# Attention on TensorE: the values product of a step put ahead of the transposes of the next unit

## The chip, the cores and the metric

The kernel runs on one core of one Trainium2 chip, in one launch. The metric is the device time of that core in microseconds (us), smaller is better. TensorE (PE) multiplies, VectorE (DVE) and ScalarE (ACT) work on the results, GpSimd (POOL) takes a little element work, and SyncE's queue (SP) issues the weight loads.

## The reference, cut to what matters

A model of two blocks on 256 tokens of width 1024. The first block has two kinds of causal attention, a cross-attention to a memory of 256 tokens and sixteen experts; the second has two layers, each with three kinds of attention beside a convolution, and a wide feed-forward part. All the attentions that the change touches have the same form:

```python
logits = einsum('bhqd,bhkd->bhqk', q, k) * scale (+ bias, + mask)
p = softmax(logits, axis=-1)          # rows: 128 queries; 128 to 512 keys
out = einsum('bhqk,bhkd->bhqd', p.astype(v.dtype), v)
# the second block's differential attention:
w = (p[:, :, 0] - lam * p[:, :, 1]).astype(v.dtype)
out = einsum('bhqk,bkhd->bqhd', w, v)
```

The probabilities `p` come out with queries on the partitions; the product with the values needs keys there, so each block of 128x128 probabilities is transposed on PE first.

## The kernel before, in words

Nearly all of the time goes into weight products in split precision: ACT rounds a loaded weight tile (L790), DVE takes the rest (L802), PE multiplies three times (L813 to L815). The order of the work of every engine is written out by hand; an engine does its instructions in that order and waits on semaphores between.

Four stages are attention: the FoX heads (`fox_units`, 8 units), cross-attention (`cross_units`, 8 units), and the mixing stage of each layer of the second block (`mix_units[0]`, 32 units; `mix_units[1]`, 16 units). A unit is one tile of 128 queries for one or two heads. Its score matrices are its "subs", its probability matrices after normalising are its "parts". In a mixing stage the units come in groups: C (differential attention, two score matrices but one part for each unit, and values only in every second unit, for two units together, `now`), A (window attention with a sink), D (neighbourhood attention). Layer 0 has C, A, D for the context and C, A, D for the tokens, layer 1 has C, A, D for the tokens.

Each engine walks the same steps i, with the units at different stages:

- PE, `pe_attention`, L1330: scores S(i) of unit i (L1341, extra terms L1346); what is left of a turn of the modulation sums (L962); transposes T(i-2) of the unit two older (L1358); the values product PV(i-3) of the unit three older (L1375); then `fill(i)`, products for the modulation (L947) and, in the mixing stages, parts of two norms (L1654, L1665, L1707, L1723, L1733).
- ACT, `act_attention`, L1379: copies of the transposed parts of unit i-2 out of PSUM (L1388), exponentials of unit i (L1397), and after the last unit of a group the group's output (`act_group_out`, L1461, L1465 or L1469); then its own fill, in which weight roundings L790 can lie.
- DVE, `dve_attention`, L1408: row maximum of unit i (L1416), the low half of a group's output (L1426), normalising of unit i-1 (L1434, L1438 or L1442 and L1444); then its fill, in which L802 can lie.

What each waits for: S(i) waits for the exponentials that last used its score banks (L1339; four banks, three in cross-attention). T waits for its normalised probabilities (`probs_ready`, L1354) and for the ACT copy of the part two older, which frees one of the two PSUM banks that transposes go to (L1356). PV waits for the ACT copy of its own unit's transposed parts (`pT_ready`, L1364) and, in the first unit of a group, for the output of the group before, which lies in the same PSUM bank (L1365 to L1369): for ACT's copy of it and, after A, D and cross, for DVE's low half too. Between C and A, A and D, and D and C there is such an edge: five in the mixing stage of layer 0, two in that of layer 1. ACT writes a group's output only after its exponentials of that step (L1402 to L1405).

```python
                pe_ada_turn_left(pe, i - 2)
                if 2 <= i < len(units) + 2:
                    ...
                        pe.wait_ge(*probs_ready.at(p["p"]))
                        if p["p"] >= 2:
                            pe.wait_ge(*pT_ready.at(p["p"] - 2))
                    ...
                if i >= 3 and units[i - 3]["now"]:
                    ...
                    pe.wait_ge(*pT_ready.at(unit["now"][-1]["p"]))
                    if g["no"] >= g["banks"]:
                        pe.wait_ge(*act_out.at(("group", emptied)))
```

Of the kernel before, what the change touches and what calls it, by code (L numbers as in the profile page):

```python
# [15 lines left out]
P = 128  # L16
# [231 lines left out]
def mixer_program(nc, a, out, counts):  # L248
# [39 lines left out]
    with ExitStack() as ctx:  # L288
# [3 lines left out]
        def signal(name):  # L292
            return Signal(ctx, nc, name, counts)
# [48 lines left out]
        bank = [ctx.enter_context(nc.psum_tensor(f"bank{i}", [P, 512], F32)) for i in range(4)]  # L342
# [3 lines left out]
        def const(name):  # L346
            off, n = CONST_AT[name]
            v = cst[:, off:off + n]
            return v.broadcast_to([P, P]) if n == 1 else v
# [5 lines left out]
        ident = const("ident")  # L355
# [89 lines left out]
        probs_ready = signal("probs_ready")  # L445
        probs_turned = signal("probs_turned")
        pT_ready = signal("pT_ready")
# [71 lines left out]
        def scores(qk, nk, extra=()):  # L519
            return dict(qk=qk, nk=nk, extra=extra)  # L520

        def part(sub, o, vals, lam=None):
            return dict(sub=sub, pv=[(o, vals)], lam=lam)
# [12 lines left out]
        def out_at(g, h, t):  # L536
            return bank[g["bank"]][head_rows(h), ((h % 4) // 2) * S + t * P:((h % 4) // 2) * S + t * P + P]

        fox_units, cross_units, mix_units = [], [], [[], []]
        for h in range(0, FOX_H, 2):  # L540
            if h % 4 == 0:
                g = group(("fox", h // 4))
            for t in range(ST):
                nk = (t + 1) * P
                subs, parts = [], []
# [8 lines left out]
        for h in range(X_HEADS):  # L554
            g = group(("cross", h), 2)
            for t in range(ST):
                s = scores([(xq[:, 2 * h + c, t * P:(t + 1) * P], xk[:, 2 * h + c, :]) for c in range(2)], S)
                pv = [(bank[g["bank"]][:, c * S + t * P:c * S + t * P + P],
                       [xv[:, b, (2 * h + c) * P:(2 * h + c + 1) * P] for b in range(ST)]) for c in range(2)]
                parts = [dict(sub=0, pv=pv, lam=None)]  # L560
                cross_units.append(dict(subs=[s], parts=parts, now=parts, group=("cross", h), last=t == 1))
        for l in range(LAYERS):
            for stream in MIX_STREAMS[l]:
                lo = stream * S
                nk = 2 * S - lo
# [3 lines left out]
                for h in range(0, 4, 2):  # L569
                    for t in range(ST):  # L570
                        waiting = []
                        for x in (h, h + 1):
                            subs = []
# [3 lines left out]
                            parts = [part(0, out_at(g, x, t), [vc2[:, b, x * HD:(x + 1) * HD] for b in blocks], l)]  # L577
# [4 lines left out]
                for pair in ((0, 3), (1, 2)):  # L582
                    for t in range(ST):
                        subs, parts = [], []
                        for i, h in enumerate(pair):
                            kv = slice((h // 2) * HD, (h // 2) * HD + HD)
                            extra = []
                            if stream == 0:
# [5 lines left out]
                                                 last=pair == (1, 2) and t == 1,  # L594
                                                 sink=slice(l * 4 + pair[0], l * 4 + pair[1] + 1, step)))
                g = group(("D", l, stream))
                for h in range(0, 4, 2):
                    for t in range(ST):
                        subs, parts = [], []
                        for x in (h, h + 1):  # L600
                            extra = []
                            if stream == 0:
# [4 lines left out]
                                                 last=h == 2 and t == 1))  # L607
# [16 lines left out]
        prob = lambda s: work[:, (s % NP_) * 512:(s % NP_) * 512 + 512]  # L624
# [330 lines left out]
        def pe_ada_turn_left(pe, last=0):  # L955

            while ada_turn_left and ada_turn_left[0][1] <= last:
                b, _ = ada_turn_left.pop(0)
                pe.wait_ge(*ada_copied.at(b))
                for m in range(2):  # L960
                    o = ada_columns(b)[:, m, :]
                    last = pe.matmul(o, ada_sums[:, m * P:(m + 1) * P], const("pick")[:, 0:o.shape[-1]], start=True, stop=True)  # L962
                last.then_inc(*ada_turned.mark(b))
# [366 lines left out]
        def pe_attention(pe, units, fill):  # L1330

            ring, first = score_ring(units[0]), units[0]["s"][0]
            for i in range(len(units) + 3):
                if i < len(units):
                    unit = units[i]
                    for n in range(len(unit["subs"][0]["qk"])):
                        for s, sc in zip(unit["s"], unit["subs"]):
                            if n == 0 and s - first >= ring:
                                pe.wait_ge(*exp_ready.at(s - ring))  # L1339
                            q, k = sc["qk"][n]  # L1340
                            last = pe.matmul(score_bank(unit, s)[:, 0:sc["nk"]], q, k, start=n == 0,  # L1341
                                             stop=n == len(sc["qk"]) - 1)
                    for n in range(len(unit["subs"][0]["extra"])):
                        for s, sc in zip(unit["s"], unit["subs"]):
                            left, right, c0, width = sc["extra"][n]
                            last = pe.matmul(score_bank(unit, s)[:, c0:c0 + width], left, right, start=False, stop=True,  # L1346
                                             skip_group_check=True)
                    last.then_inc(*scores_ready.mark(unit["u"]))
                pe_ada_turn_left(pe, i - 2)
                if 2 <= i < len(units) + 2:  # L1350
                    unit = units[i - 2]
                    nb = unit["subs"][0]["nk"] // P
                    for p in unit["parts"]:
                        pe.wait_ge(*probs_ready.at(p["p"]))  # L1354
                        if p["p"] >= 2:
                            pe.wait_ge(*pT_ready.at(p["p"] - 2))  # L1356
                        for b in range(nb):
                            last = pe.transpose(bank[2 + p["p"] % 2][:, b * P:(b + 1) * P],  # L1358
                                                prob(p["s"])[:, b * P:(b + 1) * P], ident)
                        last.then_inc(*probs_turned.mark(p["p"]))  # L1360
                if i >= 3 and units[i - 3]["now"]:
                    unit = units[i - 3]
                    g = groups[unit["group"]]
                    pe.wait_ge(*pT_ready.at(unit["now"][-1]["p"]))  # L1364
                    if g["no"] >= g["banks"]:  # L1365
                        emptied = by_no[g["no"] - g["banks"]]
                        pe.wait_ge(*act_out.at(("group", emptied)))
                        if emptied[0] in ("cross", "A", "D"):
                            pe.wait_ge(*dve_out.at(("group", emptied)))  # L1369
                    for n in range(len(unit["now"][0]["pv"])):  # L1370
                        nb = len(unit["now"][0]["pv"][n][1])
                        for b in range(nb):
                            for p in unit["now"]:
                                o, vals = p["pv"][n]
                                last = pe.matmul(o, vals[b], by_block(p["p"])[:, b, :], start=b == 0, stop=b == nb - 1)  # L1375
                    last.then_inc(*pv_done.mark(unit["u"]))
                fill(i)

        def act_attention(act, units, fill=lambda i: None):  # L1379
# [1381 lines left out]
        def _(pe):  # L2761
# [22 lines left out]
            pe.wait_ge(*dve_misc.at("forget"))  # L2784
            pe.wait_ge(*dve_misc.at("cond"))
            pe_attention(pe, fox_units, lambda i: pe_ada(pe, ada_planned("fox", i), i))
            pe.wait_ge(*act_out.at(("group", ("fox", 1))))
            pe.wait_ge(*exp_ready.at(fox_units[-1]["s"][-1]))
# [12 lines left out]
            for j in range(4):  # L2801
# [3 lines left out]
                if j == 2:  # L2805
                    pe_norm(pe, ("n1", 0, 1))
            pe.wait_ge(*dve_out.at(("xq", 3)))
            pe_attention(pe, cross_units, lambda i: pe_ada(pe, ada_planned("cross", i), i))
            def crossed(c):
                if c in (0, KC - 2):  # L2810
# [46 lines left out]
            for l in range(LAYERS):  # L2857
# [22 lines left out]
                def fill(i, l=l):  # L2880
# [3 lines left out]
                    pe_ada(pe, ada_planned(("mix", l), i), i)  # L2884

                pe_attention(pe, mix_units[l], fill)
                for step in range(len(mix_units[l]) + 3, 60):
                    run_plan(l, "pe")(pe, step)
# [451 lines left out]
```

## Time and profile before

| what | value |
|---|---|
| median of 3 runs | 1552.23 us (1548.89 to 1556.24) |
| the profiled execution | 1556.07 us, its span 1554.4 us |
| PE busy | 1503.7 us, 97% of the span |
| DVE, ACT busy | 886.2 us (57%), 709.7 us (46%) |
| HBM read over the span | 239.71 MB, 155 GB/s |

How to read the rows further down. A row of the timeline gives the start and the busy time in us, the engine, the line, the operation, what it writes and reads, how many instructions were merged into it, and in brackets how long the engine had been idle before, and what released it. A row of the windows gives a stretch, its length, and for each engine busy time and count of instructions, then the TensorE clock that was granted as a share of the full one, the busy share of the DMA engines, and GB/s. A row of the waits gives the instructions that waited, what they waited for, and total us, times, and the longest one.

### The profile page before, as it was taken

Reading aid. Unit: us, or ns where it says so; the run is one execution under the profiler, and the core shown is the slowest. Engines: PE = TensorE matmul, PEld = TensorE weight load, DVE = VectorE, ACT = ScalarE, POOL = GpSimd, SP = SyncE. Lnnn points to the kernel's source line nnn. Section 1 sums busy time; section 2 is a strip of 40 time slices with the busy share of each in tenths; the row PEclk is TensorE's granted clock in tenths of the full one; section 3 lists DMA queues with packets and bytes.
Section 4 is the critical chain, followed back from the end, with each engine's and each line's share of the span. In section 5 each row is a group of like instructions: output and inputs, shape, how many; then the busy total and the mean of one; then the engine's idle time right before and its main releaser. Section 6 shows DMA issues by size and latency. Waiting matters only on the chain.

```text
span 1554.4 us, 23591 instructions
## 1 busy us (share of the span) xinstructions
PE 1503.7 (97%) x9895; PEld 1271.4 (82%) x9895; DVE 886.2 (57%) x1249; ACT 709.7 (46%) x1069; POOL 133.6 (9%) x157
## 2 busy tenths in 40 slices
PE   7999999999999999998999999999999998999998
PEld 6986997968887788656778888888879966899998
DVE  5633656567777759878263332333257858555554
ACT  5536554446666454567333212212236457443434
POOL 3002000010000126301200000000002400000000
PEclk9999999999999999989999999999999999999999
DMA  9478558599999353501523332323263350555552
GB/s 308 143 242 274 163 177 264 182 293 268 277 294 302 84 163 108 163 1 6 131 82 115 102 101 89 108 82 102 80 184 122 109 163 1 164 183 174 186 176 68
DMA packets 228945, 242.28 MB, mean 156 GB/s; under 512 B 13096, under 2 KB 222472, under 8 KB 228712
## 3 DMA queue, kind: packets, MB, share of 16 engines
q1 hardware_dynamic: 226704, 238.19, 47.9%
q0 software_dynamic: 1600, 2.37, 2.4%
q8 instruction: 78, 1.28, 0.4%
q10 hardware_dynamic: 536, 0.22, 0.1%
q14 instruction: 27, 0.22, 0.1%
HBM read 239.71 MB, written 1.05 MB: 155 GB/s over the span
## 4 chain that ended last, share of the span: by engine, by line
PE 87%; DVE 6%; ACT 2%; DMA 2%; issue 1%; SPq 1%; DVEq 0%; ACTq 0%
PE bank L813 18%; PE bank L814 18%; PE bank L815 18%; PE score_banks L1341 3%; PE bank L1998 2%; PE bank L2005 2%; PE bank L1375 2%; PE bank L2001 2%; PE bank L912 2%; DVE small L1416 1%; PE bank L913 1%; PE bank L914 1%; PE score_banks L947 1%; PE bank L1358 1%; PE bank L839 1%; PE bank L838 1%
## 5 line engine op out<-in xcount | busy, mean ns | idle before, releaser
L802 DVE TENSOR_TENSOR w_lo<-raw,w_hi 128x2048 fp32r<-128x2048 f32 (+1 forms) x143 | 324.4, 2269 | 215.5 <-ACT w_hi L790 214.7
L813 PE MATMUL bank<-xn_hi,w_hi 128*128 128x256 f32 (+1 forms) x1216 | 401.4, 330 | 2.2 <-DVE w_lo L802 1.1
L815 PE MATMUL bank<-xn_hi,w_lo 128*128 128x256 f32 (+1 forms) x1216 | 398.4, 328 | 0.0
L814 PE MATMUL bank<-xn_lo,w_hi 128*128 128x256 f32 (+1 forms) x1216 | 398.4, 328 | 0.0
L790 ACT ACTIVATE w_hi<-raw 128x2048 fp32r<-128x2048 f32 (+1 forms) x143 | 269.6, 1886 | 126.4 <-PE bank L815 76.8
L813 PEld LDWEIGHTS bank<-xn_hi,w_hi 128*128 128x128 f32 x1216 | 231.2, 190 | 24.2 <-issue 1.8
L815 PEld LDWEIGHTS bank<-xn_hi,w_lo 128*128 128x128 f32 x1216 | 231.2, 190 | 20.1
L814 PEld LDWEIGHTS bank<-xn_lo,w_hi 128*128 128x128 f32 x1216 | 231.2, 190 | 19.8
L1845 DVE SCALAR_TENSOR_TENSOR xT<-bank,mod,xT 128x256 f32<-128x256 f32 x96 | 40.6, 478 | 119.7 <-PE bank L815 97.9
L813 PE MATMUL bank<-hid_hi,w_hi 128*128 128x256 f32 (+1 forms) x328 | 107.7, 328 | 0.6 <-DVE hid_lo L1106 0.6
L814 PE MATMUL bank<-hid_lo,w_hi 128*128 128x256 f32 (+1 forms) x328 | 106.8, 326 | 0.0
L815 PE MATMUL bank<-hid_hi,w_lo 128*128 128x256 f32 (+1 forms) x328 | 106.8, 326 | 0.0
L1416 DVE TENSOR_REDUCE small<-score_banks 128x2 f32<-128x1024 f32 (+3 forms) x64 | 57.9, 904 | 68.3 <-PE score_banks L1341 34.2
L1828 ACT ACTIVATE proj<-bank 128x512 f32<-128x512 f32 (+1 forms) x60 | 31.4, 557 | 126.9 <-PE bank L815 113.0
L1904 ACT ACTIVATE hid_hi<-work 128x1024 fp32r<-128x1024 f32 (+1 forms) x22 | 18.6, 846 | 141.8 <-DVE work L1920 141.8
L1397 ACT ACTIVATE work<-score_banks,small 128x512 f32<-128x512 f32 (+2 forms) x120 | 68.9, 585 | 18.6 <-DVE small L1416 11.5
L1625 POOL TENSOR_TENSOR proj<-proj 128x512 f32<-128x512 f32 (+1 forms) x60 | 71.1, 1185 | 56.9 <-ACT proj L1615 53.7
L813 PE MATMUL bank<-w_hi,xn_hi 128*128 128x256 f32 x256 | 73.2, 286 | 0.0
L814 PE MATMUL bank<-w_lo,xn_hi 128*128 128x256 f32 x256 | 72.4, 283 | 0.0
L815 PE MATMUL bank<-w_hi,xn_lo 128*128 128x256 f32 x256 | 72.4, 283 | 0.0
L813 PEld LDWEIGHTS bank<-hid_hi,w_hi 128*128 128x128 f32 x328 | 62.4, 190 | 7.0 <-issue 1.0
L815 PEld LDWEIGHTS bank<-hid_hi,w_lo 128*128 128x128 f32 x328 | 62.4, 190 | 5.2
(468 smaller groups left out, 2658.8 us busy)
## 6 DMA issues: line engine op xcount, KB each, us to landing
raw<-in_w_ada SPq DMA_DIRECT2D x48, 1024.0 KB, 5.6
raw<-in_w_in SPq DMA_DIRECT2D x30, 1024.0 KB, 6.4
raw<-in_w_gate SPq DMA_DIRECT2D x22, 1024.0 KB, 5.3
raw<-in_w_up SPq DMA_DIRECT2D x22, 1024.0 KB, 5.4
raw<-in_w_exp_down SPq DMA_DIRECT2D x16, 1024.0 KB, 7.6
raw<-in_w_down SPq DMA_DIRECT2D x16, 1024.0 KB, 5.4
raw<-in_w_out SPq DMA_DIRECT2D x12, 1024.0 KB, 6.1
raw<-in_w_exp_up SPq DMA_DIRECT2D x12, 1024.0 KB, 8.9
```

The costliest lines, as they stand in the source:

```text
L790: act.activation(high_half(name), raw[:, raw_slot[r], 0:k * cols], ACT.Copy)\
L802: dve.tensor_tensor(w_lo[:, raw_slot[r], 0:k * cols], raw[:, raw_slot[r], 0:k * cols], high_half(name).bitcast(F32), ALU.subtract)\
L813: pe.matmul(o, s_hi, m_hi, start=i == 0, stop=False)
L814: pe.matmul(o, s_hi, m_lo, start=False, stop=False)
L815: last = pe.matmul(o, s_lo, m_hi, start=False, stop=i == n - 1)
L912: pe.matmul(o, hi[:, c, cs], xn_hi[:, c, ts], start=first, stop=False, skip_group_check=True)
L1341: last = pe.matmul(score_bank(unit, s)[:, 0:sc["nk"]], q, k, start=n == 0, stop=n == len(sc["qk"]) - 1)
L1397: last = act.activation(prob(s)[:, 0:nk], score_bank(unit, s)[:, 0:nk], ACT.Exp, bias=nmax(s), accum_out=rsum(s))
L1416: ins = dve.tensor_reduce(nmax(s0, n), src, AX.X, ALU.max, negate=True)
L1625: pool.tensor_tensor(acc(1), acc(1), term(l, k), ALU.add).then_inc(*term_added.mark((l, k)))
L1828: last = act.activation(dst, src, ACT.Copy, scale=scale)
L1845: last = dve.scalar_tensor_tensor(out=x, in0=src, scalar=mod[:, name[1], g, s:s + 1], in1=x, op0=ALU.mult, op1=ALU.add)
```

## The change

In each step of `pe_attention` the block that multiplies PV(i-3) moves ahead of the block that transposes T(i-2). Its instructions, its waits and its semaphore are the same ones. Scores, the modulation turn and the fill keep their places, and so does every instruction of the other engines and queues.

```diff
                 pe_ada_turn_left(pe, i - 2)
-                if 2 <= i < len(units) + 2:
-                    unit = units[i - 2]
-                    nb = unit["subs"][0]["nk"] // P
-                    for p in unit["parts"]:
-                        pe.wait_ge(*probs_ready.at(p["p"]))
-                        if p["p"] >= 2:
-                            pe.wait_ge(*pT_ready.at(p["p"] - 2))
-                        for b in range(nb):
-                            last = pe.transpose(bank[2 + p["p"] % 2][:, b * P:(b + 1) * P],
-                                                prob(p["s"])[:, b * P:(b + 1) * P], ident)
-                        last.then_inc(*probs_turned.mark(p["p"]))
                 if i >= 3 and units[i - 3]["now"]:
                     ...
                     last.then_inc(*pv_done.mark(unit["u"]))
+                if 2 <= i < len(units) + 2:
+                    unit = units[i - 2]
+                    ...
+                        last.then_inc(*probs_turned.mark(p["p"]))
                 fill(i)
```

## Rows read from the trace of the kernel before

**Rows 1.** The page: busy times by engine, and the chain that ended last

```profile
PE 1503.7 (97%) x9895; PEld 1271.4 (82%) x9895; DVE 886.2 (57%) x1249; ACT 709.7 (46%) x1069; POOL 133.6 (9%) x157
...
PE 87%; DVE 6%; ACT 2%; DMA 2%; issue 1%; SPq 1%; DVEq 0%; ACTq 0%
```

**Rows 2.** Windows: the four attention stages (FoX, cross, mixing 0, mixing 1)

```profile
100.50:128.00 27.50, 26.68 (x316) 16.74 (x316) 9.71 (x33) 12.26 (x51) 0.00 (x0) 1.00 1.03 328
249.00:277.00 28.00, 26.56 (x246) 19.07 (x247) 16.01 (x42) 14.04 (x35) 0.00 (x0) 1.00 1.04 334
639.70:741.00 101.30, 90.41 (x730) 55.35 (x728) 81.02 (x180) 72.58 (x206) 8.84 (x14) 0.95 0.24 57
1258.00:1322.40 64.40, 58.02 (x488) 36.19 (x486) 51.32 (x96) 45.64 (x107) 0.00 (x0) 0.97 0.26 83
```

**Rows 3.** Waits of PE over the whole span, three of them

```profile
PE bank L1358 <- DVE work L1444: 6.9, 11, 1.5
PE bank L1358 <- DVE work L1438: 4.8, 5, 1.5
...
PE bank L1375 <- DVE xn_lo L1426: 3.2, 3, 1.1
```

**Rows 4.** Windows: two stretches of the mixing stage of layer 0

```profile
655.06:662.92 7.86, 6.40 (x52) 3.69 (x52) 7.30 (x28) 6.72 (x27) 0.00 (x0) 1.00 0.19 58
676.13:687.11 10.98, 8.49 (x59) 4.63 (x57) 10.69 (x18) 8.35 (x24) 0.00 (x0) 0.91 0.00 1
```

**Rows 5.** Timeline: first edge from C to A, layer 0, T(9) and PV(8)

```profile
660.79 0.70 PE L1358 MATMUL bank<-cst,work 128*128 128x128 f32 x4
...
661.86 0.66 PE L1375 MATMUL bank<-work 128*64 128x128 f32 x8 [0.36 <-ACT sq L1465]
```

**Rows 6.** Timeline: edge from D to C, layer 0, T(18) and PV(17)

```profile
684.59 0.72 PE L1358 MATMUL bank<-cst,work 128*128 128x128 f32 x4 [1.46 <-DVE work L1444]
685.24 1.98 PE L1375 MATMUL bank<-work,proj 128*64 128x128 f32 x16
```

**Rows 7.** Timeline: edge from C to A, layer 1, T(9) and PV(8)

```profile
1295.41 1.09 PE L1358 MATMUL bank<-cst,work 128*128 128x128 f32 x8 [1.54 <-DVE work L1438]
...
1296.76 1.09 PE L1375 MATMUL bank<-work 128*64 128x128 f32 x16 [0.26 <-ACT sq L1465]
```

**Rows 8.** Timeline: last edge from A to D and the end, layer 0

```profile
731.44 1.04 PE L1358 MATMUL bank<-cst,work 128*128 128x128 f32 x8
...
733.61 1.09 PE L1375 MATMUL bank<-work,proj 128*64 128x128 f32 x16 [1.13 <-DVE xn_lo L1426]
...
734.50 1.07 PE L1665 MATMUL bank<-cst,small 128*64 128x128 f32 x16
...
737.55 1.09 PE L1358 MATMUL bank<-cst,work 128*128 128x128 f32 x8
...
738.87 1.06 ACT L1388 ACTIVATE prob_turned<-bank 128x512 f32<-128x512 f32 x2
...
739.99 1.09 PE L1375 MATMUL bank<-prob_turned,proj 128*64 128x128 f32 x16 [0.31 <-ACT prob_turned L1388]
```

**Rows 9.** Timeline: the end of FoX attention, PV(5) and PV(6)

```profile
124.90 0.66 PE L1375 MATMUL bank<-prob_turned,proj 128*64 128x128 f32 x8
...
126.71 0.44 PE L1375 MATMUL bank<-work,proj 128*64 128x128 f32 x4
```

**Rows 10.** Timeline: the end of cross-attention, the turn and PV(7)

```profile
273.76 0.62 PE L962 MATMUL score_banks<-cst,ada_sums 128*128 128x16 f32 x4 [0.96 <-ACT ada_sums L973]
...
275.83 1.16 PE L1375 MATMUL bank<-prob_turned,proj 128*128 128x128 f32 x8 [0.29 <-ACT prob_turned L1388]
```

**Rows 11.** Windows: a stretch at half clock in the mixing stage of layer 0

```profile
684.90:695.14 10.24, 10.24 (x52) 5.70 (x49) 7.32 (x12) 5.65 (x15) 0.00 (x0) 0.51 0.01 2
```

**Rows 12.** Timeline: PE's longest idle time after a matmul, in the experts' stage

```profile
477.96 0.79 PE L1998 MATMUL bank<-w_hi,hid_hi 128*128 128x512 f32 x1 [3.24 <-DVE w_lo L1981]
```

More of the change, by code:

```diff
@@ L1376, in pe_attention @@
                     last.then_inc(*pv_done.mark(unit["u"]))
+                if 2 <= i < len(units) + 2:
+                    unit = units[i - 2]
+                    nb = unit["subs"][0]["nk"] // P
+                    for p in unit["parts"]:
+                        pe.wait_ge(*probs_ready.at(p["p"]))
+                        if p["p"] >= 2:
+                            pe.wait_ge(*pT_ready.at(p["p"] - 2))
+                        for b in range(nb):
+                            last = pe.transpose(bank[2 + p["p"] % 2][:, b * P:(b + 1) * P],
+                                                prob(p["s"])[:, b * P:(b + 1) * P], ident)
+                        last.then_inc(*probs_turned.mark(p["p"]))
                 fill(i)
```

## The prediction, written before the changed kernel was run

> **What bounds the kernel now.** I read the page first: PE is busy 97% of the span and carries 87% of the chain that ended last [rows 1]. So whatever keeps PE from its next instruction moves the end, and outside the four attention stages nothing of the change happens. The windows of those stages come next [rows 2]: together 221 us, in which PE is busy 202 and DVE 158. In FoX and cross-attention PE is nearly full, because products for the modulation fill the gaps. In the mixing stages PE is idle for 11 us of 101 and for 6 us of 64. The waits say where [rows 3]: the transposes T wait 6.9 + 4.8 = 11.7 us in 16 places for probabilities that DVE is still normalising. PV(i-3) could run in that time. PV itself waits less, most of it 3.2 us in 3 places for the output of the group before.
>
> Two windows decide what filling those waits is worth [rows 4]. Where T waits most in a row (655 to 663 and 676 to 687), DVE is busy 7.30 us of 7.86 and 10.69 of 10.98. PE waits there because DVE sets the pace; PE's order does not make DVE's maxima and normalisings shorter. PE comes earlier to the next scores, and the next T waits that much longer.
>
> **The change part by part.** Removed and added: nothing; the same matmuls, waits and semaphores are issued, so issue costs stay as they are. No DMA moves. What moves is one place in PE's queue, with these consequences.
>
> *Steps without a stop.* S, PV, T and the fill follow each other without idle time in FoX, cross-attention and the D groups in either order. T and the copy after it come later by a PV, PV earlier by a T; scores begin at the same time. Zero. The cover is that the copies have a whole S to finish in; if it is gone, PV waits for them, as at the ends below.
>
> *Waits of T on DVE.* Upper bound of the gain: all 11.7 us. Lower bound: none. By rows 4 I take it as none in the stretches where DVE is full. In the C group of tokens there are steps in which DVE waits for PE's scores, since norm products lie in PE's queue too; there I take about 1 us in each layer, to be set against the edges next.
>
> *Edges between groups.* Here PV waits for ACT's copy of the whole group before, which stands behind exponentials, and now T(i-2) is queued behind that wait. Until now T ran in its shadow. Behind T in turn are its ACT copies, and behind those the next exponentials on ACT, then DVE's normalising.
> At the first edge of layer 0, T(9) with 0.70 us ran right before PV(8), which was released by ACT [rows 5]. ACT comes no earlier, so T(9) and the next scores follow 0.7 us late, and the copies and exponentials behind them add to it: 1.1 us, by the next edge (A to D) 1.8. At the edge from D to C, T(18) waits 1.46 us and PV(17) runs 1.98 after it [rows 6]; now PV(17) fits into the wait and gives the 1.8 back. Net zero, bounds -1.5 (only the gain) to +1.8 (only the debt).
> At the tokens' C-to-A edge, T waits 1.54 us, runs 1.09, and PV waits 0.26 more for ACT [rows 7]. Now PE stands from the scores to PV, 1.54 + 1.09 + 0.26 = 2.9 us less what the chain runs earlier, and T's 1.09 us come after. In layer 0 the 1 us gained in the C group pays for it: zero. In layer 1 I find only some 0.4 us left of the gain: +0.7, bounds 0 to +1.1.
> At the last A-to-D edge T(29), 1.04 us, ran while PV(28) waited for DVE's low half, of which 1.13 us were left [rows 8]. DVE comes at the same time, so T(29) and all behind it are 1.0 us later: twice (both layers), +2.0, bounds 1.8 to 2.2.
>
> *Ends of the mixing stages.* The last steps have no scores. Before, T(31), 1.09 us, was followed by PV(30), which covered ACT's copies of T(31), 1.06 us for two halves, up to a rest of 0.31 [rows 8]. Now PV(30) needs the copies of T(30) right before it, and PV(31) those of T(31). Each is exposed by 1.06 less the half of T in which the first copy already runs (0.55) plus some 0.2 to be released: 0.7. Two of them less 0.31: +1.1 for each layer, +2.2, bounds 1.6 to 3.6.
>
> *End of FoX.* T(6) comes after PV(5), 0.66 us, and so do its copies, the copy of the modulation sums behind them on ACT, and the turn; then PV(6), 0.44 us, lies ahead of T(7) [rows 9]. 1.1 less overlap between instructions: +1.0, bounds 0.4 to 1.1.
>
> *End of cross-attention.* The turn already waits 0.96 us for ACT, and the last copy ends 0.29 us too late for PV(7) [rows 10]. T(6) behind a PV of about 1.16 us delays the turn by some 0.4, because ACT gets PV(5) sooner for the group output that stands in between; PV(6) ahead of T(7) is mostly covered by a weight rounding that holds ACT anyway. +0.6, bounds 0.3 to 1.6.
>
> *Whether PE keeps the order.* The row shows that it does: during the 1.13 us that PV(28) waits, the products L1665 stand behind it and start without idle time after it [rows 8]. The Trainium skill ("TensorE: Matmul & The Clock Gate", section "Architectural detail: the array is 16× 32×32, not 1× 128×128") says that PE's queue is a partial reorder window that can pull weight loads ahead of matmuls in flight. If that held for whole matmuls, the edges would cost nothing and the sum would be 3.8; the trace does not agree.
>
> **Sum.** 0 + 0.7 + 2.0 + 2.2 + 1.0 + 0.6 = +6.5 us. The profiled execution took 1556.07 us (span 1554.4), 0.25% more than the median of 1552.23; on the median the sum gives 1558.7 us, or 0.42% more. After these stages PE is full again, so a delay at their end reaches the end of the kernel.
>
> **The rivals.**
> *The waits come off after all.* If DVE's pace is itself set by when scores come, T's waits vanish and only the ends of FoX and cross-attention cost: 1552.2 - 11.7 + 1.6 = 1542.1 us. For it: 16 waits, of which more than half lie in steps that have a PV. Against it: DVE full in the two stretches [rows 4], and the edges that a PV cannot fill. It decides where DVE's idle time before the maxima L1416 is larger than nothing.
> *The clock falls at the new idle places.* PE was granted 0.51 of its clock for 10.24 us at 685, 1.2 GHz where it has 2.4 [rows 11], after several waits and one of 1.46 us [rows 6]; the longest idle time, 3.24 us, stands before a matmul of 0.79 us [rows 12]. The new order makes idle times of about 2.9 us at the C-to-A edges (two) and 1.04 + 1.13 = 2.2 at the last A-to-D edges (two). One more stretch of that length costs up to half of it, 5.1 us: 1563.8 us. It decides where PE's idle time comes near 3 us. The Trainium skill ("TensorE: Matmul & The Clock Gate", section "What's actually happening") states that the clock is throttled by default and that activity releases it; the two places named agree with that.
> *The old half-clock stretch goes.* With PV(17) in the wait before 684.6, PE is busier there. If the clock stays up, of the 5.1 us that it cost about 4 come back and DVE's pace takes the rest: 1554.7 us.
> *The change does not do what it says:* PE passes the waiting PV and runs T in its shadow. Then the edges' 2.7 us go: 1556.0 us.
>
> **How the numbers follow.** The forecast 0.50, the clock falling 0.26, the old stretch going 0.12, the waits coming off 0.07, PE passing 0.05. A measurement of this kernel can tell about 0.5% from no change, 7.8 us, so the bounds are 1544.5 and 1560.0. The forecast with the bounds of its costs spreads over 1556 to 1561, about a quarter of it above 1560.0: 0.13. With the falling clock's 0.26, slower has 0.39. Faster has what lies under 1544.5 of the waits coming off, 0.05. The rest, 0.56, is within 0.5%. The range leaves out most of the waits coming off and the case of two new half-clock stretches: 1549 to 1566.
>
> **What the changed profile would show.** Right: PE's waits of L1358 on DVE fall from 11.7 us to under 6, those of L1375 rise to about 16, most at the edges, with ACT's L1465 and DVE's L1426 named; FoX grows by about 1.0 us, cross-attention by 0.6, mixing by 2.1 in layer 0 and 2.8 in layer 1; ACT's last copies L1388 stand bare between T and PV; DVE's busy time is unchanged and it stays full in the stretches of rows 4. Wrong: the mixing stages get shorter, or the window of the D group holds a granted clock under 0.9, or the scores after an edge start as early as before.

## The result and the profile after

The changed kernel takes 1571.66 us (median of 4 runs, 1567.97 to 1575.97) against 1554.24 for the kernel before beside it: a ratio of 1.011, 95% interval 1.0085 to 1.0136. It is slower by 17.4 us; 1558.7 us was forecast, and the range ended at 1566. The profiled run, with a span of 1574.3 us, is the longest of the four.

The page of the changed kernel, busy times and the chain that ended last, as [rows 1]:

```profile
PE 1520.9 (97%) x9895; PEld 1279.4 (81%) x9895; DVE 891.9 (57%) x1249; ACT 709.9 (45%) x1069; POOL 134.3 (9%) x157
...
PE 88%; DVE 5%; DMA 2%; ACT 2%; issue 1%; SPq 1%; DVEq 0%; ACTq 0%
```

The instruction counts are those of before, and yet PE is busy 17 us longer. The same matmuls have become longer, and that is the first sign that a part of the loss is not in waits. The windows of the four attention stages, as [rows 2], show where:

```profile
99.60:128.90 29.30, 27.49 (x316) 17.03 (x316) 9.72 (x33) 12.26 (x52) 0.00 (x0) 1.00 1.00 322
252.20:280.80 28.60, 26.38 (x244) 18.83 (x245) 16.42 (x42) 14.15 (x36) 0.00 (x0) 1.00 1.03 330
643.30:757.10 113.80, 102.28 (x730) 60.35 (x728) 81.85 (x180) 72.52 (x206) 10.10 (x16) 0.84 0.23 54
1274.90:1341.60 66.70, 57.59 (x486) 35.92 (x485) 51.34 (x96) 45.87 (x107) 0.00 (x0) 0.97 0.25 80
```

In the mixing stage of layer 0 PE's busy time goes from 90.41 to 102.28 us with the same 730 instructions, and the granted clock of the stage from 0.95 to 0.84. The other stages keep their clock. Measured from the first scores (L1341) to the first instruction behind the stage, FoX takes 29.42 us (27.65 before), cross-attention 28.09 (27.56), mixing 113.73 (101.25) and 66.67 (64.12). Those are +1.8, +0.5, +12.5 and +2.6.

The waits of PE in the changed kernel, as [rows 3]; L1364 is now PV, L1374 T:

```profile
PE bank L1364 <- ACT sq L1465: 7.3, 3, 3.0
PE bank L1364 <- DVE xn_lo L1426: 5.5, 3, 2.0
...
PE bank L1364 <- ACT prob_turned L1388: 3.8, 6, 0.9
...
PE bank L1374 <- DVE work L1444: 1.1, 3, 0.7
```

T's waits on DVE went from 11.7 us to 1.1. PV's went to 18.1, with L1364's 1.5 for the other tile of the copies L1388. The timeline of PE shows the stops at the edges and the end of mixing in layer 0, as [rows 5, 8]:

```profile
669.00 0.66 PE L1364 MATMUL bank<-work 128*64 128x128 f32 x8 [1.64 <-ACT sq L1465]
...
680.10 0.66 PE L1364 MATMUL bank<-work,proj 128*64 128x128 f32 x8 [1.48 <-DVE xn_lo L1426]
...
727.91 1.09 PE L1364 MATMUL bank<-work 128*64 128x128 f32 x16 [3.02 <-ACT sq L1465]
...
747.45 1.09 PE L1364 MATMUL bank<-work,proj 128*64 128x128 f32 x16 [2.01 <-DVE xn_lo L1426]
...
753.23 1.09 PE L1364 MATMUL bank<-work,proj 128*64 128x128 f32 x16 [0.74 <-ACT work L1388]
...
756.08 1.09 PE L1364 MATMUL bank<-prob_turned,proj 128*64 128x128 f32 x16 [0.74 <-ACT prob_turned L1388]
```

These are the stops that were forecast: 3.02 and 2.01 us at the tokens' edges, 0.74 twice at the end. What was not forecast is the clock. Windows of the same profile: two stretches at half clock, the idle place ahead of the second, and the rest of the stage.

```profile
654.40:664.60 10.20, 10.20 (x46) 5.41 (x46) 6.50 (x18) 5.27 (x21) 0.00 (x0) 0.50 0.61 194
681.80:709.00 27.20, 27.20 (x112) 13.51 (x109) 18.58 (x30) 13.88 (x39) 0.00 (x0) 0.50 0.00 1
678.62:680.10 1.48, 0.00 (x1) 0.03 (x1) 1.40 (x4) 0.21 (x1) 0.00 (x0) 1.00 0.00 0
...
712.00:757.00 45.00, 38.08 (x340) 26.77 (x340) 34.99 (x70) 32.05 (x71) 10.10 (x16) 1.00 0.22 17
```

From 681.8 to 709.0 PE runs at 1.2 GHz, half of its 2.4, and is busy for all 27.20 us of it. The stretch begins 1.7 us behind the end of the idle 1.48 us of the first A-to-D edge. It holds the C group of the tokens; before, 10.24 us of that group were at half clock [rows 11]. So T does not wait there: PE itself, at half speed, has become the slowest engine (DVE is busy 18.58 of the 27.20 us). The other stretch, 654.4 to 664.6, lies in the C group of the context. Before's profile has none there, but the profile of e3 has a longer one there in the old order; so it is not put down to the change.

### The profile page after: what moved, and what is told of

Its sections match the earlier page's. It is cut to its first block, busy times and chain, and to the rows that moved or that the text cites. A ratio compares the mean times of both kernels' runs of the same rounds, so it can differ in the third digit from the quotient of the medians.

```text
span 1574.3 us, 23591 instructions
## 1 busy us (share of the span) xinstructions
PE 1520.9 (97%) x9895; PEld 1279.4 (81%) x9895; DVE 891.9 (57%) x1249; ACT 709.9 (45%) x1069; POOL 134.3 (9%) x157
## 4 chain that ended last, share of the span: by engine, by line
PE 88%; DVE 5%; DMA 2%; ACT 2%; issue 1%; SPq 1%; DVEq 0%; ACTq 0%
PE bank L813 18%; PE bank L814 18%; PE bank L815 18%; PE score_banks L1341 3%; PE bank L1364 3%; PE bank L1998 2%; PE bank L2005 2%; PE bank L1374 2%; PE bank L2001 2%; PE score_banks L947 1%; PE bank L947 1%; PE bank L912 1%; PE bank L914 1%; PE bank L913 1%; PE bank L839 1%; PE bank L838 1%
## 5 line engine op out<-in xcount | busy, mean ns | idle before, releaser
L1828 ACT ACTIVATE proj<-bank 128x512 f32<-128x512 f32 (+1 forms) x60 | 31.3, 557 | 127.0 <-PE bank L815 113.0
L1341 PE MATMUL score_banks<-proj 64*128 64x512 f32 (+5 forms) x256 | 69.5, 593 | 1.6 <-DVE proj L1855 0.9
```

## The experiments

At the start two theories stood. **CLOCK**: the order costs about what was forecast, and the rest is PE's clock, brought down by the new idle places. **ORDER**: the order itself costs the rest, by stops that the sum missed. Later runs ask which part of the change brings the clock down.

Two measures carry the comparison. The first is a run's half-clock time: PE has two levels, so it is 2 x (1 - granted clock of the run) x span. In the 75 runs of the kernel before that stand beside the experiments it is 29.5 us in the mean, and over these runs the time rises by 0.32 us for each us of it. The second is a kernel's cost at equal half-clock time: one common slope and one level for each kernel, fitted through all 172 runs. The slope comes out at 0.34 (the eight runs of the changed kernel alone give 0.35), and the level is given against before's, with a standard error of 0.4 to 0.7 us.

| values first in | us (runs) | ratio, interval | half clock, mean us | at equal half clock | mixing 0 / 1, us, profile |
|---|---|---|---|---|---|
| nothing (before) | 1555.7 (75) | 1 | 29.5 | 0 | 101.25 / 64.12 |
| everything (changed) | 1571.66 (4) | 1.011, 1.0085-1.0136 | 54.2 | +8.5 | 113.73 / 66.67 |
| everything, again (e12) | 1570.72 (4) | 1.0088, 1.0062-1.0114 | 50.2 | +9.1 | 113.22 / 68.29 |
| e1: all but edges and ends | 1551.27 (10) | 0.9976, 0.996-0.9991 | 27.9 | -2.6 | 99.97 / 61.82 |
| e2: edges and ends | 1569.0 (4) | 1.0129, 1.0068-1.0189 | 49.6 | +10.6 | 106.77 / 65.82 |
| e3: FoX and cross | 1559.01 (8) | 1.0018, 1.0002-1.0034 | 33.5 | +2.1 | 104.82 / 62.56 |
| e4: everything, C steps and edges filled | 1585.13 (4) | 1.0204, 1.0182-1.0226 | 26.9 | +31.3 | 113.77 / 71.99 |
| e5: everything, edges filled | 1566.96 (5) | 1.0081, 1.0054-1.0107 | 36.9 | +6.8 | 103.66 / 66.73 |
| e7: steps of mixing | 1551.92 (12) | 0.9986, 0.9971-1.0001 | 29.2 | -3.2 | 100.27 / 61.84 |
| e8: edges | 1564.61 (6) | 1.006, 1.0037-1.0084 | 34.4 | +6.6 | 107.84 / 67.43 |
| e9: ends | 1557.6 (10) | 1.0023, 1.0004-1.0042 | 29.9 | +3.3 | 105.45 / 65.22 |
| e10: steps and edges of mixing | 1562.02 (10) | 1.0063, 1.0034-1.0091 | 44.7 | +4.2 | 105.49 / 67.25 |
| e11: all but edges | 1557.6 (10) | 1.0018, 1.0005-1.0031 | 36.4 | +1.2 | 101.6 / 66.11 |
| e13: all but A-to-D edges | 1562.89 (10) | 1.004, 1.0016-1.0064 | 39.7 | +4.3 | 105.06 / 68.72 |

A profile is one run, and where its half-clock stretches lie is partly chance: the last column is to be read beside the means. The edit of the changed kernel is the same in all of them: the blocks of PV and T become functions, and one line chooses their order (CONDITION is `True` in e4 and e5).

```diff
-                if i >= 3 and units[i - 3]["now"]:
-                    ...
-                if 2 <= i < len(units) + 2:
-                    ...
+                def values():
+                    ...
+                def transposes():
+                    ...
+                edge = 3 <= i < len(units) + 3 and units[i - 3]["now"] and i >= 4 and units[i - 3]["group"] != units[i - 4]["group"]
+                end = i >= len(units)
+                order = (values, transposes) if CONDITION else (transposes, values)
+                for part in order:
+                    part()
```

**e1, plain steps.** CONDITION is `not (end or edge and units[i - 3]["group"][0] in ("A", "D"))`.

> The new order everywhere but at the C-to-A and A-to-D edges and in the last three steps of each attention, which keep the old one. Theory CLOCK (the new idle time at edges and ends brings most of the added time by way of stretches at half clock): with that idle time gone, the time at half clock falls from the 69 us of the changed kernel's profile (granted 0.978 of 1574 us) back towards the 31 us of the kernel before, the mixing stage of layer 0 takes 101 to 105 us, and the ratio to the kernel before is 0.997 to 1.004. Theory ORDER (the move itself lengthens every step, the clock is beside the point): the mixing stage of layer 0 stays above 109 us and the ratio at 1.007 or more.

Measured: 0.9976, faster than the kernel before, and mixing 0 at 100 us, one less than CLOCK's numbers. The loss sits in the edges and the ends. The steps of FoX show one small cost that I had at zero: FoX took 28.36 us against 27.65. Timeline of PE in the kernel before, one step of FoX from S to the fill L947:

```profile
118.97 0.29 PE L1346 MATMUL score_banks<-cst 128*128 128x128 bf16 x2
119.09 0.39 PE L1358 MATMUL bank<-cst,work 128*128 128x128 f32 x2
119.41 0.66 PE L1375 MATMUL bank<-prob_turned,proj 128*64 128x128 f32 x8
120.00 1.07 PE L947 MATMUL bank<-raw,cond 128*32 128x256 f32 x16
```

The same step in e1:

```profile
112.28 0.29 PE L1346 MATMUL score_banks<-cst 128*128 128x128 bf16 x2
112.50 0.66 PE L1365 MATMUL bank<-prob_turned,proj 128*64 128x128 f32 x8
113.08 0.44 PE L1377 MATMUL bank<-cst,work 128*128 128x128 f32 x2
113.45 1.07 PE L947 MATMUL bank<-raw,cond 128*32 128x256 f32 x16
```

From the last scores to the fill it is 1.03 us before and 1.17 here: PV starts 0.22 us behind the last scores where T started 0.12 behind them, and T in front of the fill takes 0.37 where it took 0.32. Five such steps are the 0.7 us.

**e2, edges and ends.** CONDITION is e1's without the `not`.

> The new order only at the C-to-A and A-to-D edges and in the last three steps of each attention; all other steps keep the old one. CLOCK: nearly all of the cost is there, ratio 1.006 to 1.012, half clock 50 us or more in the profile, and a stretch of it right after FoX (stick stage 123 us from its first scores to those of cross-attention, 120.5 before). ORDER: some 30 of 64 steps are changed, so a ratio of 1.003 to 1.006 with half clock near 31 us.

Measured: 1.0129, with 49.6 us of half-clock time in the mean of four runs, of which one alone has 85.5. The profile is the fastest of them and has only 34.4; its clock and the stage behind FoX missed the numbers, the ratio came out above them. The two halves of the change are opposite in sign.

**e3, FoX and cross-attention.** CONDITION is `units[0]["group"][0] in ("fox", "cross")`.

> The new order only in FoX and cross-attention; both mixing stages keep the old one. Both theories: FoX 1.0 to 1.8 us longer, cross-attention 0.5. CLOCK: the stick stage behind FoX takes 2.7 us longer at half clock, as in the changed kernel, and the mixing stages are as before, 101 and 64 us; ratio 1.002 to 1.004. ORDER: the stick stage is as before; ratio 1.001 to 1.002.

Measured: 1.0018, just under CLOCK's numbers and within ORDER's; FoX +1.8 and cross-attention +0.5 us, close to the +2.1 at equal half clock. The stage behind FoX takes 1.4 us longer, between the two theories. The mixing stages, expected as before, took 104.82 and 62.56 us although their order is the old one: layer 0 has 23.9 us of half clock in this profile. Windows of e3 on its two stretches, the first in the C group of the context:

```profile
655.50:669.10 13.60, 13.47 (x61) 6.79 (x60) 9.29 (x31) 9.01 (x35) 0.00 (x0) 0.50 0.43 136
693.10:703.20 10.10, 10.10 (x49) 5.77 (x50) 6.97 (x12) 5.81 (x15) 0.00 (x0) 0.50 0.01 2
```

So the change is not needed for a stretch in the context's C group, and of the 27 us of half clock that this stage has more in the changed kernel's profile than in before's, some 10 are not shown to come from the change. In the changed kernel's profile 6.8 us of half clock follow FoX at 129 us. They are absent in the profile of e12, which is the same kernel, and 3.4 us are there in e8, which leaves FoX alone. So they are not put down to the change.

**e4, filled.** Everything new, and products of 512 columns that nothing reads in each step of the C groups and at the edges.

```diff
+                    pe.wait_ge(*pT_ready.at(here - 2))
+                    pe_keep(pe, bank[2 + here % 2][:, :], n_keep)
```

> The changed kernel with matmuls put in whose result nobody reads: three or four of 512 columns ahead of the values at each C-to-A and A-to-D edge, one ahead of each step of the C groups, all into the bank that the next transposes overwrite. CLOCK: PE stays busy at the edges, the mixing stage of layer 0 falls from 113.7 us to 101 to 107, half clock in it from 37 us to under 15, and the ratio is 1.001 to 1.007, although PE does more. ORDER: more work on PE, so the mixing stage is as long or longer, ratio 1.011 or more.

Measured: 1.0204. Window over the mixing stage of e4, and its filling line (least, median and most ns of one instruction, first and last start; two instructions make a product):

```profile
640.00:755.00 115.00, 112.75 (x795) 64.36 (x794) 83.23 (x182) 71.17 (x204) 11.39 (x17) 1.00 0.22 51
```

```profile
L1222 PE MATMUL bank<-cst x56: 592/592/697, 649.8 to 747.2; 128*128 128x512 f32 x56
```

The clock is 1.00 over the whole stage, so filled idle places do hold it, but 28 products of some 0.95 us cost as much as the clock gives back: 113.77 us, as in the changed kernel. The time missed CLOCK's numbers and lies in ORDER's, 1.011 or more; but the products are work of their own, so this filling was too coarse to tell the theories apart by the time.

**e5, edges filled.** The same filling at the edges alone, one to three products that fit into the stop.

> The new order everywhere, and ahead of the step's two parts at the C-to-A and A-to-D edges of the mixing stages one to three products of 512 columns that nothing reads (9 of layer 0's and layer 1's idle places of 1.5 to 3.0 us get one to three of them, about 0.95 us each at full clock). Theory EDGES (idle time of PE at the edges is what brings the clock down in the C and D groups behind it): half-clock time in mixing stage 0 falls from the changed kernel's 37 us to 20 or less, the stage takes at most 108 us against 113.7, ratio 1.004 to 1.009. Theory STEPS (PE's load within the C steps brings it down, wherever it stood before): half-clock time in mixing stage 0 stays at 30 us or more, the stage takes 113 to 116, ratio 1.011 to 1.015.

All numbers are those of theory EDGES: 1.0081, mixing 0 at 103.66 us, 13.6 us of half clock in that stage, and 36.9 us in the mean of five runs (19 to 50) where the changed kernel has 54.2. Timeline of PE in e5 at the first A-to-D edge:

```profile
674.81 1.13 PE L1222 MATMUL bank<-cst 128*128 128x512 f32 x2
676.37 0.66 PE L1365 MATMUL bank<-work,proj 128*64 128x128 f32 x8 [0.43 <-DVE xn_lo L1441]
...
677.54 1.13 PE L1341 MATMUL score_banks<-proj 32*128 32x512 f32 x4
```

Of 1.48 us of idle time 0.43 are left, and the scores of the C group take 1.13 us instead of 2.08. PV waits as long as before for DVE; only PE's idle time is gone.

**e7, e8, e9: steps, edges, ends, each by itself.** CONDITION for e7 is `units[0]["group"][0] == "C" and not (end or edge and units[i - 3]["group"][0] in ("A", "D"))`, for e8 the edge term, for e9 `end`.

> Values first in the steps of the mixing stages alone, and there neither at the C-to-A and A-to-D edges nor in the last three steps. If the steps of FoX cost 0.14 us each by themselves, FoX returns to 27.6 us (28.4 where its plain steps had the new order too) and the time is 0.7 us under that kernel's 1551.3: ratio 0.996 to 0.998, mixing stages 99 to 101.5 and 61 to 64 us. If the gain there was the clock's chance alone, mixing stage 1 takes 63.5 to 64.5 and the ratio is 0.999 to 1.001.

> Values first at the C-to-A and A-to-D edges of the mixing stages alone. Theory EDGES: debt of about 1 us at each last edge and some at the first ones, and idle places that bring the clock down: mixing stage 0 at least 104 us, mixing stage 1 at least 65.5, ratio 1.003 to 1.009. Theory ORDER ALONE (edges cost their worked-out debt and no clock): stages 102 to 103 and 65 us, half-clock time as before within 4 us, ratio 1.001 to 1.002.

> Values first in the last three steps of every attention alone. Worked out in the prediction: FoX +1.0, cross-attention +0.6, the mixing stages +1.1 each, together 3.8 us and no clock: ratio 1.0015 to 1.0035, mixing stages 102.0 to 102.6 and 64.8 to 65.4 us at the half-clock time of before. If the ends too bring the clock down in the projections behind them, half-clock time grows by 10 us or more and the ratio is 1.004 to 1.007.

The steps gain: 0.9986, just above its numbers, at equal half clock -3.2 us. The interval touches 1, so the gain of e7 is not shown by the ratio alone; e1 has the same steps and lies clear of 1. FoX returned to 27.64 us as expected. The waits of PE in e7 (L1377 is T):

```profile
PE bank L1377 <- DVE work L1453: 4.6, 9, 1.0
PE bank L1377 <- DVE work L1447: 3.5, 3, 1.7
```

T still waits 8.1 of 11.7 us for DVE, although PV is out of its way. That is the DVE bound of [rows 4], and why only some 3 us came.

The edges cost 1.006 and both stages fall into the numbers of EDGES. But most of it is the order's own stops, +6.6 us at equal half clock; some 5 us more half clock than before are 1.6 us at 0.34. The waits of PV in e8 are the stops of the changed kernel, 6.4 and 5.5 us:

```profile
PE bank L1365 <- ACT sq L1474: 6.4, 3, 2.9
PE bank L1365 <- DVE xn_lo L1435: 5.5, 3, 2.0
```

The ends cost 1.0023, as worked out, and no clock: 29.9 us in the mean. (The profile's 105.45 us of mixing 0 hold 20 us of half clock, twice as much as in before's profile; the mean of the runs does not bear that out.)

**e10, e11 and the changed kernel again.** CONDITION for e10 is `units[0]["group"][0] == "C" and not end`, for e11 `not (edge and units[i - 3]["group"][0] in ("A", "D"))`.

> Values first in the mixing stages without their last three steps, edges included; FoX and cross-attention in the old order. At equal half-clock time the steps alone stood 3 us under before and the edges alone 7 us over it, so the order by itself gives +3.5 us. Theory JOINT CLOCK (the shortened steps and the idle edges together bring the clock down further than either alone): half-clock time in the mean of the runs 10 us or more over before's, another +3 to +8 us, ratio 1.004 to 1.008, mixing stage 0 at 105 us or more in the profile. Theory SUM (the parts add and the clock does not): ratio 1.001 to 1.003.

> The changed kernel with the old order at the C-to-A and A-to-D edges alone. The steps gain 3 us, the ends cost 3.4, the steps of FoX 0.7: about +1 us and no more half-clock time than before: ratio 0.999 to 1.003, mixing stages 100 to 103 and 62 to 64.5 us. If the ends or the steps bring the clock down as well, half-clock time grows by 10 us or more in the mean and the ratio is 1.004 or more.

> The changed kernel once more beside the two above, on their chip: ratio 1.009 to 1.013, half-clock time in the mean of the runs 20 us or more over before's, mixing stage 0 at 108 us or more. If the clock's part was the chance of four runs, the ratio is 1.004 to 1.007 (the order's own 8 us is 1.005).

The numbers of e10 are those of JOINT CLOCK. Steps and edges together have 44.7 us of half clock, 15 over before's; alone they had none and 5 over it. But single runs of e10 lie between 25 and 69 us, and the 10 us that it has over the sum of its parts are not clear of that scatter: that the two act together is not shown. The order by itself adds up, -3.2 + 6.6 = 3.4 against 4.2 measured. With the edges undone 1.0018 is left and 36.4 us, 7 us over before's, where no more than before's was expected; the ratio and mixing 0 are within the numbers, mixing 1 (66.11) is 1.6 us above them. Against the changed kernel, whose eight runs have 52.2 us, the edges undone take 16 us of half clock away, which is clear of the scatter. The repeated kernel shows the same loss as the first time (1.0088, just under its numbers), with 50.2 us. Window on its long stretch, which begins 1.6 us behind the same 1.48 us of idle time:

```profile
680.30:700.80 20.50, 20.50 (x82) 9.85 (x82) 13.39 (x22) 11.01 (x31) 0.00 (x0) 0.50 0.00 1
```

**e13, A-to-D edges undone.** CONDITION is `not (edge and units[i - 3]["group"][0] == "D")`.

> The changed kernel with the old order at the A-to-D edges alone (three of them); the C-to-A edges stay values first. In both profiles of the changed kernel the long half-clock stretch of mixing stage 0 (27 and 20 us) begins at the 1.48 us of idle time at the first A-to-D edge. Theory D EDGE (that idle place, right ahead of the C group of tokens, lets it begin): no half-clock stretch of over 14 us in mixing stage 0, half-clock time 10 us or more under the changed kernel's mean of 52, stage 102 to 107 us, ratio 1.003 to 1.007. Theory C EDGE (the longer idle places of 1.64 and 3.02 us at the C-to-A edges do it): half-clock time within 8 us of the changed kernel's, stage 109 us or more, ratio 1.008 or more.

All numbers are those of D EDGE: 1.004, 39.7 us of half clock, mixing 0 at 105.06 us, the longest stretch of its profile 13.7 us. The evidence is the mean, 12.5 us under the changed kernel's 52.2 and just clear of the scatter (22 to 60 us in single runs). That one profile has no long stretch says little, as the profiles of e2, e8 and e10 have none either. Timeline of PE in e13 at that edge and in the C group behind it:

```profile
682.03 0.66 PE L1365 MATMUL bank<-work,proj 128*64 128x128 f32 x8 [0.90 <-DVE xn_lo L1435]
682.62 1.13 PE L1341 MATMUL score_banks<-proj 32*128 32x512 f32 x4
...
691.54 0.66 PE L1377 MATMUL bank<-cst,work 128*128 128x128 f32 x4 [0.86 <-DVE work L1453]
```

And the same group of the changed kernel:

```profile
684.92 2.08 PE L1341 MATMUL score_banks<-proj 32*128 32x512 f32 x4
686.93 1.12 PE L1364 MATMUL bank<-work,proj 128*64 128x128 f32 x8
687.99 1.12 PE L1374 MATMUL bank<-cst,work 128*128 128x128 f32 x4
```

With 0.90 us of idle time instead of 1.48 the C group starts at full clock, its scores take 1.13 us, and T waits for DVE again. What the edges' own 4.5 us (8.8, the mean of the changed kernel's two levels, less 4.3) are made of was not taken apart.

## Why the prediction was wrong

**The sum at unchanged clock** came out near its terms. By the prediction's own parts the steps gain 1.8 (the wait before PV(17)), 1.0 and 0.4: -3.2, and e7 has -3.2. That these agree so closely is luck. The 1.8 was to come from PV(17), whose 1.98 us in [rows 6] were read at half clock: [rows 11] begins at 684.9. At full clock, in e7, it takes 1.09 us, and T behind it still waits for DVE:

```profile
683.32 1.09 PE L1365 MATMUL bank<-work,proj 128*64 128x128 f32 x16
684.66 0.66 PE L1377 MATMUL bank<-cst,work 128*128 128x128 f32 x4 [0.25 <-DVE work L1453]
```

By layer, the profile of e7 has -1.0 in layer 0 at the same 10.2 us of half clock as before, where the parts say -2.8, and in layer 1 -0.7 against e3 (both without half clock), where they say -0.4. The edges cost 1.8, twice 1.1 and 2.0: +6.0, and e8 has +6.6. The ends cost 1.0 + 0.6 + 2.2 = +3.8, and e9 has +3.3. The term that failed by its size is "Steps without a stop": zero was wrong by 0.14 us in each of five steps of FoX, +0.7. The four parts as measured make +7.4. In all the order costs +8.5 and +9.1 in the two sets of runs of the changed kernel, where +6.5 was forecast; the 1.4 between 7.4 and their mean of 8.8 was not traced.

**The step that failed is the clock**, twice over. The likeliest case took the granted clock as unchanged. And the rival that had it fall, with a chance of 0.26, was priced at one more stretch of 10.24 us, and placed "where PE's idle time comes near 3 us"; the case of two new stretches was left out of the range. The half-clock time grew by 22.7 us in the mean of both sets of runs (52.2 against 29.5), which is two such stretches, at 0.34 some 7.6 us. The runs of the changed kernel have 44 to 69 us each, the 75 of before 12 to 50. Between the means of all runs of the two kernels stand 16.4 us, 8.8 for the order and 7.6 for the clock; the fit divides the 16.4 in this way, so that they add up is no check of it.

The place was not the longest idle time either. Behind the stops of 3.02 and 2.01 us in the first profile the clock stays at 1.00 (712 to 757 above); in both profiles the long stretch comes behind the 1.48 us just ahead of the tokens' C group. The prediction had this group before its eyes: the half-clock stretch of [rows 11] follows a wait of 1.46 us in it [rows 6]. The new order lengthens the idle place ahead of the group from 0.90 us (as in e13) to 1.48 and shortens the one in its middle (0.25 in e7). A stretch that begins ahead of the group has the whole of it to run in; that this is why it became so long is argued, not shown.

**The reference** moved too: the median of before is 1554.24 with one run more, 2.0 us above the 1552.23 on which the forecast stands, 2 of the 13 us by which it missed.

**Point by point.** FoX +1.0 forecast, +1.8 measured, of which 0.7 is the steps. Cross-attention +0.6, measured +0.5. Mixing in layer 1 +2.8, measured +2.6. Mixing in layer 0 +2.1, measured +12.5. T's waits under 6 and PV's about 16 us: 1.1 and 18.1, but T's fell so far because PE slowed down, as e7's 8.1 show. DVE was to stay full in the stretches of [rows 4]; in the tokens' C group it is busy 18.58 of 27.20 us. The sign named against the forecast, a granted clock under 0.9 in the window of the D group, does not show in the tokens' D group (1.00 from 712 to 757); the fall lies in their C group. The exposed copies at the ends were taken as 0.7 us each and are 0.74.

**The rivals.** The waits do not come off: T still waits in e7. PE does not pass the waiting PV: at the tokens' C-to-A edge DVE had the probabilities for T ready at 726.9 us (its L1438 starts at 726.02 and takes 0.88), PE stood until 727.91, ran PV and then T at 728.94:

```profile
726.02 0.88 DVE L1438 TENSOR_SCALAR work<-work,small 128x512 f32<-128x512 f32 x2
728.94 1.09 PE L1374 MATMUL bank<-cst,work 128*128 128x128 f32 x8
```

The old half-clock stretch did not go, it grew. The clock's fall was the right rival, with too small a chance and too small a price. The Trainium skill ("TensorE: Matmul & The Clock Gate", section "Terms") puts the penalty of throttled time at one minus the clock's share, 0.5 us per us here. The runs give 0.32 to 0.34; that part of the slow time lies beside waits for DVE would explain it, as T's vanished waits suggest, but that was only argued.

**What stays open.** The same 1.48 us do not always bring the clock down: they stand at the same edge in the profiles of e2, e8 and e10 too, and no long stretch follows in any of the three. The idle place is thus not enough by itself. Timeline of PE in e10:

```profile
676.31 0.66 PE L1365 MATMUL bank<-work,proj 128*64 128x128 f32 x8 [1.48 <-DVE xn_lo L1435]
```

The ten runs of e10 range from 1558.2 us at a clock of 0.990 to 1577.95 at 0.978. What decides between them was not settled. Nor was why the stops of 3.02 and 2.01 us do less: behind them the repeated kernel has 3.4 us of half clock each, the first profile none.

## What to carry to other kernels

A reordering that trades many short waits for a few long ones has to be priced twice, once at the clock as it is and once with every new stop as a possible start of a half-clock stretch. In the two profiles here the length of the stop did not set the price, and the long stretch lay in a group that had already been seen at half clock: look which group follows a stop. A half-clock time is to be compared over many runs, since a single profile can put a stretch where the change has no part in it (e3). When a change moves a block everywhere, split it by kind of step: here the steps gained 3 us, the edges and ends lost 10, and e1, which takes the first without the others, beats both kernels (1551.27 us, 0.24% under the kernel before).

## What was unexpected in the hardware

PE stayed at 1.2 GHz for 27.2 us while it was busy all the time, on scores of 32 rows, transposes and PV; in the repeated kernel for 20.5 us. The Trainium skill ("TensorE: Matmul & The Clock Gate", section "What's actually happening") says that activity releases the throttle. These windows differ from that as far as the busy time of PE is taken for activity: 27.20 us of 27.20 did not release it. The prediction took the stretch of [rows 11] to agree with that sentence, but there too PE was busy for all of the 10.24 us. Both long stretches followed the same idle place, which three other profiles have without such a stretch. In the runs in which it is shorter, by filling (e5) or by the old order (e13), the half-clock time is 12 to 15 us under the 52.2 of the changed kernel; single runs of these two lie between 19 and 60 us.
